# Sharing a bisection's last counts between VectorE and ScalarE, with a planner's new orders, in a hybrid attention layer on eight cores

## Chip, cores and metric

The kernel runs on the 8 cores of one Trainium2 chip, each core on its own 256 of the 2048 positions, without communication. The metric is the device time in microseconds of the slowest core; the median of several executions is compared. Engines: TensorE (PE), VectorE (DVE), ScalarE (ACT), GpSimd (POOL) and SyncE (SP).

## What is computed

One layer with two groups of attention heads, a gated output projection and a LayerNorm. Cut to what matters:

```python
proj = x @ w_in                                   # split into qa, ka, va, ga, qi, ki, wi, qb, kb, vb, gb
score = einsum(w_blk * idx_scale, relu(qi . ki))  # 4 indexer heads; keys after the query's chunk: -inf
_, idx = top_k(score, 256)                        # of 2048 keys, for each query
ya = softmax(qa . ka[idx] * scale - slope * |t - idx|) @ va[idx]      # 8 heads, shared k and v
yb = sliding_window_attention(qb, kb, vb, sinks)  # 2 chunks of 64, ALiBi, learned sinks
y = concat(ya * silu(ga), yb * silu(gb)) @ w_out
x = layer_norm(2 ** 0.25 * x + y)
```

## The kernel before

Each core owns four chunks of 64 queries, chosen so that every core has the same work: slot s sees at most 512 (s + 1) keys. Two slots make a pair of 128 queries: pair 0 reads 1024 keys, pair 1 2048. Products are taken in split form: an operand is rounded on ScalarE (hi) and VectorE or GpSimd subtracts (lo), so that one product is three matmuls.

The stages, in order of time:

- Start. SyncE loads eight pieces of x (x0 to x7), the windows xw and the weights; ScalarE rounds them (round_x, round_w), VectorE and GpSimd make the low parts (split_x, split_w at L1250 and L1241; GpSimd's at L637). GpSimd first issues its constant loads (L622 to L625): numbers and limit, then ident, halves, heads and minus_sink. TensorE runs short warm-up matmuls, number (L934: key positions to all partitions by a matmul with a row of ones, in plain float32), keys and vals per piece of x, weigh, own(0), turn_wi (L1008, which waits for ident and its three neighbours in const_in[0]), own(1) and so on.
- Indexer. Per 512 keys: dots (TensorE), relu_piece in PSUM (ScalarE), index_sum (VectorE, L1298). When a pair's scores are complete, sortable (L1306 to L1308) turns them into int32 that sort like floats and takes the upper 16 bits as keys.
- Top 256 by bisection. 16 steps on the upper 16 bits, then 16 on the lower ones (begin(p, 1) makes these keys). A step counts the keys above a level, tests the count against 256, and moves the level. Pair 0 counts on ScalarE (L836, L839, L841: Sign with an accumulated sum), pair 1 on VectorE (L1329, L1335, L1341), each step behind the one before by a semaphore. Meanwhile TensorE makes the own projections and group B's window attention, which VectorE and ScalarE serve between counts.
- find_level and select (L1347 to L1361) make the mask of the kept keys; above (ScalarE, L845) counts the keys above the level for the ties. scan and scan_max (TensorE; VectorE L1439) give each query's largest logit, place_max (L1454) puts it into qa_ext.
- Attention A. Per slot and 128 keys a unit: logits (L1126 to L1130), exp_a (two Exp for hi and whole), the low part (low_a: GpSimd for slots 0 and 1, VectorE for 2 and 3), values (L1150 to L1159). For slots 2 and 3 the softmax's sum is gathered in prob_sum, one half by VectorE, one by GpSimd (add_a), and turn_sum turns both halves by eight matmuls; spread, share_out and gate_out normalise and gate.
- Output. project_b, project_a and project_lo (all L1190), then residual, norm (with a root on GpSimd) and the stores.

The order of every engine's pieces is a string (SYNC_ORDER, GPSIMD_ORDER, SCALAR_ORDER, TENSOR_ORDER, VECTOR_ORDER), run word by word; each piece waits on semaphores for what it needs, and an engine takes its pieces strictly in that order. The granted clock of TensorE has two levels, 1.2 and 2.4 GHz; a share of 0.5 is the lower one.

Of the kernel before, what the change touches and what calls it, by code (L numbers as in the profile page):

```python
# [28 lines left out]
F32 = mybir.dt.float32  # L29
# [8 lines left out]
P = 128  # L38
# [90 lines left out]

def low_on_pool(s, kt):  # L130
    return s not in SUMMED


def add_on_pool(s, kt):
    return kt % 5 in (1, 3)
# [63 lines left out]
constants split_xw split_x load_w_hi*2 split_x split_w load_w_hi split_w*2 split_x split_xw constants load_w_hi  # L199
constants load_w_hi split_w load_w_hi*2 split_w load_w_hi split_w*2 load_w_hi*3 split_w*2 load_w_hi*2 level_b  # L200
constants split_w level_b load_w_hi*2 split_w*5 level_b constants load_w_hi*2 split_w load_w_hi split_w level_b
split_w load_wo_hi*3 split_yb split_wo*2 load_wo_hi low_a*5 split_wo low_a*3 split_wo low_a*4 load_wo_hi split_wo
load_wo_hi*3 split_wo*3 add_a*11 root*2
# [3 lines left out]
leave_wi hi_ka relu*2 leave_va round_x relu*2 leave_va relu round_x relu hi_ki hi_ka round_x relu*2 count hi_ki relu  # L207
leave_va hi_ka relu count leave_va relu*2 count*4 hi_kb count*2 hi_va leave_vb count hi_va count hi_qb count*2 hi_qb
hi_va count hi_qb count*2 hi_qb count hi_va hi_qa exp_b hi_qa copy_b place_vb exp_b hi_qa count hi_qa count*2 copy_b
count exp_b count*2 silu_b count silu_b count*3 silu_b*2 count*2 exp_b copy_b count*2 silu_a count*2 copy_b round_yb  # L210
silu_a above silu_a*2 exp_a*7 leave_a exp_a*5 above leave_a round_ya exp_a*15 leave_a exp_a*13 leave_a
"""
TENSOR_ORDER = """
warm_up*4 number keys vals keys vals keys vals weigh own turn_wi own keys vals dots*2 keys vals dots*2 keys dots vals
dots keys dots*2 keys dots vals dots vals dots*2 turn_va own*2 turn_va keep_warm own turn_va*2 own*4 window own window
turn_vb turn_b own*2 turn_b mix_b window keep_warm own window own turn_b own*2 mix_b own mix_b own turn_b mix_b own
scan*2 own scan*6 turn_max project_b logits*3 values logits values logits values logits*2 values*2 logits values
turn_sum logits*2 values logits values spread project_b*2 logits values scan values project_b*3 values*2 scan turn_sum
project_b*2 spread scan*3 project_b scan*2 project_b scan*2 project_b scan project_b*2 scan*2 project_a scan project_b
scan project_b scan project_a scan project_a project_b project_a turn_max project_lo project_a logits project_a  # L220
logits*3 project_a*2 values project_lo logits*2 values logits values*3 logits*3 values logits values*2 logits values
logits values logits values logits values logits values logits*2 values logits values*2 turn_sum logits values logits
spread values*2 logits*3 values*2 logits*2 values*3 logits*2 values*2 turn_sum values*2 spread project_a*7 project_lo
project_a project_lo
# [3 lines left out]
sum split_x sum*2 sortable begin sum*2 low_ki low_ka sum*3 low_ka low_ki sum*3 sortable begin count test move count  # L228
low_kb test move count low_va test low_va move count test move count test move low_qb count test low_qb move low_va
count low_qb test move count test move low_qb count low_va test bias_b move low_qa count share_b test bias_b move  # L230
count low_qa test begin move low_qa share_b count test move count test move bias_b count test low_qa move count
share_b test move count test move begin bias_b count test gate_b move count test move count test gate_b move count
test gate_b move count share_b test move count level test move count gate_b test select move scan_max*8 count
place_max test move count test move count test place_max move count test move count test move count test move count
test move count test move share_a count test move level gate_a select share_a scan_max*3 gate_a scan_max*9 split_ya
scan_max*4 place_max residual place_max low_a*2 add_a*2 low_a residual low_a*2 add_a low_a add_a low_a*2 add_a low_a
add_a low_a add_a low_a*2 add_a low_a*2 add_a low_a join_a low_a add_a low_a*2 add_a share_a low_a add_a low_a gate_a
low_a add_a low_a*3 add_a low_a*2 add_a*3 low_a*2 share_a join_a gate_a split_ya norm residual*2 norm
# [26 lines left out]
def core_kernel(nc, x_parts, x_windows, x_own, w_tiles, w_va, w_wi, w_out, sink, ln_g, ln_b, c_numbers, c_limit, c_key_rows,  # L265
                c_query_rows, c_upper, c_power, c_bias, c_ident, c_halves, c_heads, out):
    with ExitStack() as ctx:
# [21 lines left out]
        mask = sb(ctx, "mask", [P, COLS], BF16)  # L289
        wi = sb(ctx, "wi", [P, PAIRS, IH], F32)  # L290
        level = sb(ctx, "level", [P, 2, PAIRS], F32)
        tests = sb(ctx, "tests", [P, 2, PAIRS], F32)
        few = sb(ctx, "few", [P, PAIRS], F32)
        level_up = sb(ctx, "level_up", [P, PAIRS], F32)
        n_above = sb(ctx, "n_above", [P, PAIRS], F32)
# [1361 lines left out]
```

## Time and profile before

| | us |
|---|---|
| median of 3 runs | 337.5 (336.58 to 337.74) |
| profiled execution | 335.65 |
| its span, slowest core (6) | 333.9 |
| spans of the cores | 319.9 to 333.9 |
| busy on core 6: PE / DVE / ACT / POOL | 278.2 / 279.0 / 187.4 / 157.6 |
| chain that ended last: DVE / PE / ACT / DMA / issue | 38% / 30% / 17% / 6% / 5% |
| first count of pair 1 begins, core 6 | 91.5 |
| select(0) begins / last scan of pair 0 ends | 181.9 / 198.0 |
| last count of pair 1 begins / select(1) ends | 223.2 / 240.4 |
| last scan of pair 1 ends / last exp ends | 266.9 / 307.8 |

The span is that of the slowest core, from its first to its last instruction. Busy shares are averages over stages with different limits. A matmul's end is modelled, and a group of lines may mix shapes. What ends a wait is inferred from semaphores.

### The profile page before, as it was taken

What the parts mean: (1) busy time and instruction counts of PE and PEld (TensorE: products, weight loads), DVE (VectorE), ACT (ScalarE), POOL (GpSimd) and SP (SyncE); (2) the same over time, 40 slices, a digit from 0 to 9 for tenths busy, and PEclk for the clock granted to TensorE, in tenths of its full rate; (3) what the DMA queues carried; (4) which work ended last, traced back from release to release, by engine and by line L of the source; (5) the groups of instructions that cost most, each with busy time, mean ns of one, the idle gap of its engine ahead of it and who ended that gap; (6) DMA issues with size and microseconds to landing.
All of it is one profiled execution on the core that took longest, in us unless ns stands there. A gap on an engine that the chain in (4) does not pass through costs nothing.

```text
span 333.9 us, 4580 instructions; the slowest of 8 cores (319.9 to 333.9 us)
## 1 busy us (share of the span) xinstructions
PE 278.2 (83%) x1636; PEld 222.3 (67%) x1636; DVE 279.0 (84%) x421; ACT 187.4 (56%) x362; POOL 157.6 (47%) x117
## 2 busy tenths in 40 slices
PE   8999999797988786897556968879479999998790
PEld 8599898786878785787545835446236766665470
DVE  0459948876999999999998899999988988888466
ACT  1457675499999766899996404634000058956000
POOL 4006695270225765495612257982670017758011
PEclk9779999799999997999796997999778999999558
DMA  7999777400599899957600199202560000000011
GB/s 190 261 323 299 252 214 247 121 1 1 141 227 334 253 317 207 325 154 237 203 2 0 32 328 325 72 1 62 145 234 0 0 2 0 0 1 3 0 63 63
DMA packets 12598, 47.08 MB, mean 141 GB/s; under 512 B 2544, under 2 KB 2560, under 8 KB 10912
## 3 DMA queue, kind: packets, MB, share of 16 engines
q1 hardware_dynamic: 7936, 29.12, 28.2%
q0 software_dynamic: 4640, 17.68, 18.7%
q8 instruction: 13, 0.21, 0.2%
q14 instruction: 9, 0.07, 0.1%
HBM read 46.00 MB, written 1.05 MB: 141 GB/s over the span
## 4 chain that ended last, share of the span: by engine, by line
DVE 38%; PE 30%; ACT 17%; DMA 6%; issue 5%; POOL 1%; SPq 1%; POOLq 0%; DVEq 0%; ACTq 0%
DVE mask L1329 14%; PE psum L917 11%; DMA x_lo_whole<-x_parts 6%; ACT mask L836 6%; PE psum L1190 6%; DVE w_lo L1241 3%; DVE x_lo L1250 3%; PE psum L1150 2%; PE psum L1152 2%; PE psum L1126 2%; PE psum L1127 2%; DVE score L1298 2%; PE psum L1128 2%; DVE score L1357 2%; ACT tests L839 2%
## 5 line engine op out<-in xcount | busy, mean ns | idle before, releaser
L1329 DVE TENSOR_SCALAR_CACHE_REDUCE mask<-key,level 128x2048 bf16<-128x2048 int16 (+1 forms) x32 | 75.0, 2344 | 0.9
L917 PE MATMUL psum<-xw_hi,w_hi 128*128 128x256 f32 (+1 forms) x112 | 35.5, 317 | 3.0 <-DVE kb_lo L1368 1.0
L836 ACT ACTIVATE mask<-key,level 128x1024 bf16<-128x1024 int16 (+1 forms) x32 | 36.7, 1146 | 0.6
L917 PE MATMUL psum<-xw_lo,w_hi 128*128 128x256 f32 (+1 forms) x112 | 34.5, 308 | 0.0
L917 PE MATMUL psum<-xw_hi,w_lo 128*128 128x256 f32 (+1 forms) x112 | 34.4, 307 | 0.0
L873 ACT ACTIVATE prob_hi<-psum 128x512 fp32r<-128x512 f32 x28 | 16.7, 598 | 28.4 <-PE psum L1128 24.8
L637 POOL TENSOR_TENSOR w_lo<-w_lo_whole,w_hi 128x1024 fp32r<-128x1024 f32 x12 | 28.5, 2386 | 5.6 <-DMA w_hi<-w_tiles 5.6
L1250 DVE TENSOR_TENSOR x_lo<-x_lo_whole,x_hi 128x2048 fp32r<-128x2048 f32 x5 | 13.4, 2684 | 15.4 <-ACT x_hi L714 15.4
L917 PEld LDWEIGHTS psum<-xw_hi,w_hi 128*128 128x128 f32 x112 | 22.7, 202 | 5.1 <-issue 3.2
L1127 PE MATMUL psum<-qa_mix,ka_mix 128*128 128x512 f32 x40 | 24.1, 602 | 0.0
L714 ACT ACTIVATE x_hi<-x_lo_whole 128x2048 fp32r<-128x2048 f32 x8 | 15.3, 1912 | 14.2 <-DMA x_lo_whole<-x_parts 14.2
L917 PEld LDWEIGHTS psum<-xw_lo,w_hi 128*128 128x128 f32 x112 | 22.6, 202 | 0.6
L917 PEld LDWEIGHTS psum<-xw_hi,w_lo 128*128 128x128 f32 x112 | 22.6, 202 | 0.6
L1459 DVE TENSOR_TENSOR prob_lo<-psum,prob_hi 128x512 fp32r<-128x512 f32 x28 | 18.6, 684 | 3.0 <-ACT psum L874 2.8
L917 PE MATMUL psum<-ka_ext,qa_ext 128*128 128x512 f32 x48 | 20.0, 453 | 1.3 <-DVE row_top L1439 0.6
L880 ACT ACTIVATE prob<-psum 128x512 f32<-128x512 f32 x12 | 7.2, 598 | 23.7 <-PE psum L1130 16.3
L637 POOL TENSOR_TENSOR xw_lo<-xw_lo_whole,xw_hi 128x2048 fp32r<-128x2048 f32 x2 | 9.2, 4614 | 23.6 <-ACT xw_hi L714 23.6
L637 POOL TENSOR_TENSOR wo_lo_begin<-wo_lo_begin_whole,wo_hi 128x1024 fp32r<-128x1024 f32 x6 | 14.4, 2402 | 11.9 <-DMA wo_hi<-w_out 11.9
L637 POOL TENSOR_TENSOR x_lo<-x_lo_whole,x_hi 128x2048 fp32r<-128x2048 f32 x3 | 13.9, 4626 | 13.0 <-ACT x_hi L714 13.0
L917 PE MATMUL psum<-x_hi,kk_hi 128*128 128x256 f32 x64 | 19.0, 298 | 0.0
L917 PE MATMUL psum<-x_lo,kk_hi 128*128 128x256 f32 x64 | 18.9, 295 | 0.0
L917 PE MATMUL psum<-x_hi,kk_lo 128*128 128x256 f32 x64 | 18.8, 293 | 0.0
(218 smaller groups left out, 887.6 us busy)
## 6 DMA issues: line engine op xcount, KB each, us to landing
x_lo_whole<-x_parts SPq DMA_DIRECT2D x8, 1024.0 KB, 7.4
w_lo_whole<-w_tiles SPq DMA_DIRECT2D x14, 512.0 KB, 7.0
w_hi<-w_tiles POOLq DMA_DIRECT2D x12, 512.0 KB, 7.0
wo_hi<-w_out POOLq DMA_DIRECT2D x8, 512.0 KB, 6.5
late_w_lo_whole<-w_tiles SPq DMA_DIRECT2D x6, 512.0 KB, 6.4
late_w_hi<-w_tiles POOLq DMA_DIRECT2D x6, 512.0 KB, 7.5
wo_lo_begin_whole<-w_out SPq DMA_DIRECT2D x6, 512.0 KB, 10.1
xw_lo_whole<-x_windows SPq DMA_DIRECT2D x2, 1024.0 KB, 12.7
```

The costliest lines, as they stand in the source:

```text
L637: return g.tensor_tensor(lo, whole, hi.bitcast(F32), ALU.subtract)
L714: return nc.scalar.activation(dst, src, ACT.Copy, **kw)
L836: nc.scalar.activation(mask[:, columns(0)], keys, ACT.Sign, scale=-1.0, bias=u, accum_out=tests[:, 0, 0:1]).then_inc(counted[0], 1)
L873: nc.scalar.activation(prob_hi_u, logits, ACT.Exp, scale=HD ** -0.5)
L880: nc.scalar.activation(prob[:, u % 3, :], logits, ACT.Exp, scale=HD ** -0.5)
L917: last = pe.matmul(o, a, b, start=(n == 0), stop=(n == len(triples) - 1))
L1127: pe.matmul(o, ka_mix[:, ks], qa_mix[:, s // 2, :, rows], start=False, stop=False)
L1190: return pe.matmul(psum[:, 4 + 2 * p + m, :], y[:, k % 4, rows], w[:, cols], **flags)
L1241: v.tensor_tensor(lo, whole, hi.bitcast(F32), ALU.subtract).then_inc(w_lo_ok[0], 1)
L1250: v.tensor_tensor(lo, whole, hi.bitcast(F32), ALU.subtract).then_inc(x_lo_ok[0], 1)
L1329: v.tensor_scalar(mask[:, columns(1)], keys, u, None, ALU.is_ge, ALU.add, accum_out=tests[:, 0, 1:2]).then_inc(counted[1], 1)
L1459: v.tensor_tensor(prob_lo[:, u % 4, :], psum[:, logits_bank(s, u), :], prob_hi[:, u % 4, :].bitcast(F32), ALU.subtract).then_inc(a_low[0], 1)
```

## The change

- The counts 23 to 31 of pair 1 are shared by columns: VectorE counts 1280 of the 2048 columns, ScalarE 768 (side_count, a Sign with accumulation, and an Identity that turns it into the number still needed). VectorE's test compares with that number, behind a new semaphore rest_ok.
- sortable(1) runs in two halves of 1024 columns, the first before the last four sums are complete.
- turn_sum is parted: turn_side_sum turns GpSimd's half of the sum, turn_sum VectorE's, for slots 2 and 3. GpSimd adds unit 12 where it added 11 and 13: its units in a slot are 1, 3, 6, 8, 10 and 12.
- number uses float32r operands.
- Short matmuls fill two pauses of TensorE: fill_pause (8) before keys(1), hold_clock (4 and 7) around the last spread.
- GpSimd's four constant loads for const_in[0] come after its first split_xw. The orders of GpSimd, ScalarE, TensorE and VectorE are new; SyncE's is as before. On ScalarE one side stands between each one or two exp_a of slots 0 and 1, copy_b(3) and above(0) are earlier, hi_ki(2) and hi_ka(2) precede relu(4). On VectorE count 22 stands among the scans of pair 0, and both place_max of pair 0 follow the last scan directly. On TensorE project_b's parts are spread differently, and four values of the last slot precede its turn_sum.

```diff
+SHARED = range(23, 32)
+BY_DVE = NK[1] - 768
+BY_ACT = NK[1] - BY_DVE
...
 def add_on_pool(s, kt):
-    return kt % 5 in (1, 3)
+    return kt in (1, 3, 6, 8, 10, 12)
...
 GPSIMD_ORDER = """
-constants split_xw split_x load_w_hi*2 split_x split_w load_w_hi split_w*2 split_x split_xw constants load_w_hi
...
+constants split_xw constants split_x load_w_hi*2 split_x split_w load_w_hi split_w*2 split_x split_xw constants
...
 SCALAR_ORDER = """
...
+silu_a round_yb silu_a*2 side exp_a*2 side exp_a side exp_a*2 side exp_a side leave_a side exp_a side exp_a side exp_a
+side exp_a above exp_a*2 leave_a round_ya exp_a*15 leave_a exp_a*13 leave_a
...
 TENSOR_ORDER = """
...
-logits*3 values*2 logits*2 values*3 logits*2 values*2 turn_sum values*2 spread project_a*7 project_lo
-project_a project_lo
...
+logits values*4 turn_side_sum turn_sum values hold_clock spread hold_clock project_a*4 project_lo project_a*4
+project_lo
...
-            ones_row = sb(first, "ones_row", [1, P], F32)
+            ones_row = sb(first, "ones_row", [1, P], F32R)
...
             def constants(i):
                 if i == 0:
-                    pool.dma_start(numbers[:, :], c_numbers).then_inc(const_in[1], 16)
+                    pool.dma_start(numbers[:, :], c_numbers.bitcast(F32R)).then_inc(const_in[1], 16)
                     pool.dma_start(limit[:, :], c_limit).then_inc(const_in[1], 16)
+                elif i == 1:
                     for dst, src in ((ident[:, :], c_ident), (halves[:, :], c_halves), (heads[:, :, :], c_heads), (minus_sink[:, :], sink)):
                         pool.dma_start(dst, src).then_inc(const_in[0], 16)
...
+            def side_count(i):
+                u = level[:, i // 16, 1:2]
+                if i % 16 == 0:
+                    act.wait_ge(begun[1], i // 16 + 1)
+                else:
+                    act.wait_ge(moved[1], i)
+                keys = (key16_1[:, :] if i < 16 else key16_1[:, :].bitcast(U16))[:, BY_DVE:NK[1]]
+                nc.scalar.activation(mask[:, KO[1] + BY_DVE:KO[1] + NK[1]], keys, ACT.Sign, scale=-1.0, bias=u,
+                                     accum_out=side[:, 0:1]).then_inc(sided, 1)
+                act.wait_ge(sided, i - SHARED[0] + 1)
+
+                nc.scalar.activation(side[:, 1:2], side[:, 0:1], ACT.Identity, scale=0.5, bias=side_below[:, :]).then_inc(rest_ok, 1)
...
+            def fill_pause():
+
+                for _ in range(8):
+                    pe.matmul(psum[0:HD, 1, 0:HD], ones[:, :], ones[:, :], start=True, stop=True)
+
+            def hold_clock(n):
+
+                pe.wait_ge(a_gated, SLOTS - 1)
+                pe.wait_ge(a_low[0], lows_before(SLOTS, 0)[0])
+                pe.wait_ge(a_added[0], adds_before(SLOTS, 0)[0])
+                for _ in range(n):
+                    pe.matmul(psum[0:HD, 0, 0:HD], ones[:, :], ones[:, :], start=True, stop=True)
...
+            def turn_side_sum(s):
...
+                pe.wait_ge(a_added[1], pool_steps(s + 1, 0))
+                for t in range(4):
+                    pe.matmul(psum[:, spread_bank(s), t:t + 1], prob_sum[:, s % 2, 1, P * t:P * t + P], ones[:, 0:1],
+                              start=(t == 0), stop=False)
...
-            def sortable(p):
+            def sortable(p, c):
...
+                dve.wait_ge(sum_step, 4 * (KO[p] + c + 1024) // 512)
...
+                n = BY_DVE if i in SHARED else NK[1]
+                keys = (key16_1[:, :] if i < 16 else key16_1[:, :].bitcast(U16))[:, 0:n]
+                v.tensor_scalar(mask[:, KO[1]:KO[1] + n], keys, u, None, ALU.is_ge, ALU.add,
                                 accum_out=tests[:, 0, 1:2]).then_inc(counted[1], 1)
...
+                enough = float(TOPK)
+                if i in SHARED:
+                    dve.wait_ge(rest_ok, i - SHARED[0] + 1)
+                    enough = side[:, 1:2]
+                v.tensor_scalar(tests[:, 1, 1:2], tests[:, 0, 1:2], enough, 0.5, ALU.is_ge,
                                 ALU.subtract).then_inc(tested[1], 1)
```

## Rows read from the trace of the kernel before

**Rows 1.** Cores: span from first to last instruction and mean granted clock.

```profile
core 2: 319.9 us, clock 0.944
...
core 6: 333.9 us, clock 0.919
```

**Rows 2.** Timeline, core 6, VectorE's last counts: start us, us, engine, line, operation.

```profile
210.69 2.35 DVE L1329 TENSOR_SCALAR_CACHE_REDUCE mask<-key,level 128x2048 bf16<-128x2048 uint16 x1
...
213.52 2.35 DVE L1329 TENSOR_SCALAR_CACHE_REDUCE mask<-key,level 128x2048 bf16<-128x2048 uint16 x1
...
223.15 2.33 DVE L1329 TENSOR_SCALAR_CACHE_REDUCE mask<-key,level 128x2048 bf16<-128x2048 uint16 x1
```

**Rows 3.** DMA issues in 0 to 45 us: queue, count, KB, us to landing.

```profile
xw_lo_whole<-x_windows SPq DMA_DIRECT2D x1, 1024.0 KB, 16.3
...
heads<-c_heads POOLq DMA_DIRECT2D x1, 256.0 KB, 8.5
...
minus_sink<-sink POOLq DMA_DIRECT2D x1, 2.0 KB, 12.3
```

**Rows 4.** Timeline at the start: number, GpSimd's first split_xw, turn_wi.

```profile
11.20 5.17 PE L934 MATMUL psum<-numbers,ones_row 1*128 1x512 f32 x8
...
26.61 4.62 POOL L637 TENSOR_TENSOR xw_lo<-xw_lo_whole,xw_hi 128x2048 fp32r<-128x2048 f32 x1 [21.77 <-ACT xw_hi L714]
...
38.03 0.28 PE L1008 MATMUL psum<-ident,wi_rows 4*128 4x4 f32 x2
```

**Rows 5.** Timeline: VectorE's split of x6 and GpSimd's split_w beside it.

```profile
54.54 4.28 DVE L1250 TENSOR_TENSOR x_lo<-x_lo_whole,x_hi 128x2048 fp32r<-128x2048 f32 x1 [0.81 <-ACT x_hi L714]
...
54.26 2.40 POOL L637 TENSOR_TENSOR w_lo<-w_lo_whole,w_hi 128x1024 fp32r<-128x1024 f32 x1 [2.17 <-DMA w_hi<-w_tiles]
```

**Rows 6.** The same split of x6 on core 2.

```profile
52.18 2.28 DVE L1250 TENSOR_TENSOR x_lo<-x_lo_whole,x_hi 128x2048 fp32r<-128x2048 f32 x1
```

**Rows 7.** Timeline, VectorE: a late sum with its wait, sortable(1)'s first step, count 0.

```profile
76.99 0.75 DVE L1298 SCALAR_TENSOR_TENSOR score<-psum,wi,mask 128x512 f32<-128x512 f32 x1 [1.53 <-ACT psum L768]
...
86.49 1.23 DVE L1306 TENSOR_SCALAR dist<-score 128x2048 int32<-128x2048 int32 x1
...
91.46 2.35 DVE L1329 TENSOR_SCALAR_CACHE_REDUCE mask<-key,level 128x2048 bf16<-128x2048 int16 x1
```

**Rows 8.** Timeline, ScalarE: relu(4) and the wait before it.

```profile
61.91 1.01 ACT L768 ACTIVATE psum<-psum 128x1024 f32<-128x1024 f32 x1 [5.08 <-PE psum L917]
```

**Rows 9.** Waits of VectorE: us in total, times, longest; scan_max on scan.

```profile
DVE unused L1439 <- PE psum L917: 2.6, 4, 0.9
```

**Rows 10.** Groups of ScalarE by form: pair 0's count, its small steps (busy us, mean ns).

```profile
L836 ACT ACTIVATE mask<-key,level 128x1024 bf16<-128x1024 uint16 x16 | 18.3, 1145 | 0.3
...
L839 ACT ACTIVATE tests<-tests,few_below 128x1 f32<-128x1 f32 x32 | 9.4, 295 | 1.0
...
L836 ACT ACTIVATION_READ_ACCUMULATOR mask<-key,level 128x1 f32 x32 | 6.0, 189 | 0.0
```

**Rows 11.** Timeline: place_max(0) on VectorE, the first Exp of units 1 and 2.

```profile
200.34 0.68 DVE L1454 SCALAR_TENSOR_TENSOR qa_ext<-psum,ident 8x512 fp32r<-8x512 f32 x1
...
204.67 0.60 ACT L880 ACTIVATE prob<-psum 128x512 f32<-128x512 f32 x1 [0.58 <-PE psum L1130]
...
205.65 0.60 ACT L880 ACTIVATE prob<-psum 128x512 f32<-128x512 f32 x1
```

**Rows 12.** Timeline, GpSimd: five low_a of slots 0 and 1 in a row.

```profile
205.23 6.59 POOL L667 TENSOR_TENSOR prob_lo<-prob,prob_hi 128x512 fp32r<-128x512 f32 x5
```

**Rows 13.** Chain of waits in the tail: start us, us, what (turn_sum; project_a, project_lo).

```profile
309.42 2.80 PE psum L917 x16
...
317.69 7.28 PE psum L1190 x18
```

**Rows 14.** Busy us by engine, then granted clock, 310 to 324 us, core 6.

```profile
310.00:324.00 14.00, 12.34 (x33) 8.48 (x34) 7.48 (x14) 0.59 (x1) 1.47 (x1) 0.51 0.08 29
```

**Rows 15.** The same on core 0.

```profile
310.00:324.00 14.00, 11.24 (x46) 7.79 (x46) 9.77 (x19) 0.59 (x1) 1.51 (x2) 0.88 0.10 37
```

More of the change, by code:

```diff
@@ L206 @@
 round_x round_w*2 round_x round_wi round_x*2 round_w*2 hi_ka round_x wi_rows round_x hi_qi hi_ki round_x hi_qi hi_ki
[L207 to L210, printed above, removed]
@@ L211 @@
-silu_a above silu_a*2 exp_a*7 leave_a exp_a*5 above leave_a round_ya exp_a*15 leave_a exp_a*13 leave_a
+leave_wi hi_ka relu*2 leave_va round_x relu*2 leave_va hi_ki hi_ka relu round_x relu leave_va round_x relu*2 count
+relu hi_ki hi_ka relu count leave_va relu*2 count*3 hi_va hi_kb count*2 hi_va count*2 leave_vb count hi_qb count*2
+hi_va hi_qb count hi_qb hi_va hi_qb count*3 hi_qa exp_b hi_qa place_vb exp_b hi_qa count*2 copy_b hi_qa count copy_b
+count*2 exp_b silu_b count*3 silu_b count silu_b count silu_b exp_b count*3 copy_b silu_a count*2 copy_b count above
@@ L217 @@
[L217 to L221, printed above, removed]
@@ L222 @@
-logits values logits values logits values logits values logits*2 values logits values*2 turn_sum logits values logits
-spread values*2 logits*3 values*2 logits*2 values*3 logits*2 values*2 turn_sum values*2 spread project_a*7 project_lo
-project_a project_lo
+warm_up*4 number keys vals fill_pause keys vals keys vals weigh own turn_wi own keys vals dots*2 keys vals dots*2 keys
+dots vals dots keys dots*2 keys dots vals dots vals dots*2 own turn_va*2 own*3 turn_va keep_warm own turn_va own*2
+window own turn_vb window own window turn_b own mix_b turn_b own keep_warm window own turn_b own*3 mix_b*2 turn_b own
@@ new lines @@
+mix_b own scan*2 own scan*6 turn_max logits*3 values*2 logits*3 values logits values project_b values logits project_b
+values turn_sum logits project_b values*2 logits project_b spread values scan logits project_b*2 logits values*2 scan
+values project_b turn_sum spread scan project_b scan project_b scan project_b scan project_b scan*3 project_b scan
+project_b scan project_a scan*2 project_b scan project_b project_a scan*2 project_b project_a*3 turn_max project_lo
+logits*3 project_a*2 logits*2 values*2 logits values logits project_a values logits values project_lo logits values
@@ L227 @@
 split_x split_w*2 split_x see split_x split_wi see split_w low_ka split_w split_x low_ki low_qi*2 sum low_ka low_ki
[L228 to L236, printed above, removed]
@@ L237 @@
-add_a low_a add_a low_a*2 add_a low_a*2 add_a low_a join_a low_a add_a low_a*2 add_a share_a low_a add_a low_a gate_a
-low_a add_a low_a*3 add_a low_a*2 add_a*3 low_a*2 share_a join_a gate_a split_ya norm residual*2 norm
+sum split_x sum*2 sortable begin sum*2 low_ki low_ka sum*2 sortable sum low_ka low_ki sum*3 sortable begin count test
+move count test low_va move low_kb count test move count low_va test move count test low_qb move count low_va test
+low_qb move count low_qb test move count test move low_qb count low_va test bias_b move low_qa count share_b test
@@ new lines @@
+bias_b move count test begin low_qa move count share_b test low_qa move count test move count test bias_b move count
+test share_b move low_qa count bias_b test move begin count test gate_b move count share_b test move gate_b count test
+move count gate_b test move count test move count level test gate_b select move scan_max*2 count test scan_max*4 move
+scan_max*2 place_max*2 count test move count test move count test move count test move count test move count test move
+count test move count test move share_a count test move level gate_a select share_a scan_max*2 gate_a scan_max*12
@@ L239 @@
+split_ya scan_max*2 place_max residual place_max add_a low_a*3 add_a low_a add_a low_a*3 add_a low_a add_a residual
+low_a add_a low_a*2 add_a low_a add_a low_a*3 add_a join_a low_a*2 add_a low_a share_a add_a low_a*2 add_a gate_a
+low_a add_a low_a*3 add_a low_a*2 add_a low_a add_a*2 low_a share_a join_a gate_a split_ya norm residual*2 norm
 """
@@ L702, in _ @@
             run(GPSIMD_ORDER, {
-                "constants": (constants, each(5)), "split_x": (split_x, [(m,) for m in range(N_X) if x_on_pool(m)]),
+                "constants": (constants, each(6)), "split_x": (split_x, [(m,) for m in range(N_X) if x_on_pool(m)]),
                 "split_xw": (split_xw, [(1,), (0,)]), "load_w_hi": (load_w_hi, each(KB, N_TILES)),
```

63 lines of the change are left out of this document (34 added, 29 removed).

## The prediction

> **What bounds the kernel now.** I read the cores first: the slowest is core 6, and core 2 runs the same program 14 us shorter at a higher clock [rows 1]. So part of the time is each core's luck of phase, and the metric takes the worst of eight. Next the chain of waits that ended last, by engine (shares in the table above): it passes through VectorE, TensorE and ScalarE in turn, so no engine bounds the whole, its stages do. Then, in order of time, the stretches of the timeline: until 38 us arrivals of x and the splits; to 91 us TensorE, ScalarE and VectorE hand each other dots, relu and sums; to 178 us VectorE counts pair 1 beside ScalarE's counts of pair 0; then select(0), the scans of pair 0 and nine more counts of pair 1 on VectorE alone, 2.83 us from one to the next, the last begun at 223.15 [rows 2]; select(1) and 16 scans to 267 us; 41 us of logits and values with TensorE nearly full; and a tail of short dependent steps. The profiled execution took 335.65 us, 1.75 us more than its span and 1.85 us below the median of the three runs; I work against it and add the 1.85 us at the end.
>
> **The start (a).** Four constant loads (ident, halves, heads, minus_sink) move behind GpSimd's first split_xw. Ahead of it they competed with x and the weights: heads took 8.5 us from issue to landing, minus_sink 12.3 us, the 1 MB of xw 16.3 us [rows 3]. Without them x1, x2 and xw should land some 2 us earlier (heads' 256 KB and 0.1 MB of others at the 0.2 MB per us or less that such short packets get). number in one pass instead of 5.17 us [rows 4] frees TensorE by 2 to 4 us, and fill_pause lies in the pause that this opens before keys(1). So TensorE could be ready for turn_wi near 35.5 us, not 38.03 [rows 4]. But turn_wi waits for all four constants. GpSimd issues them only when split_xw ends (31.2 us now [rows 4], 29 us with xw 2 us earlier), over some 2 us, and by the landings of [rows 3] the last arrives 7 to 12 us after 31 us: 38 to 43 us. Behind turn_wi on TensorE stand own(1), keys(3) and all that follows; GpSimd's next split_x is pushed by under 1 us. I take 38.5 us for turn_wi, no gain. A second effect favours the change: VectorE's split of x6 took 4.28 us because GpSimd's split_w began 0.3 us before it [rows 5], while on core 2 VectorE came first and took 2.28 us [rows 6]. GpSimd's side depends on x5 (earlier now), VectorE's on x6 (not earlier if TensorE is held), so the two should part. The Trainium skill (SBUF — State Buffer, "Who interferes with whom") says that of two such instructions the one that starts first keeps the shared port for its whole length; by that the term is 0 or 2.0 us and nothing between, and the two rows agree. I take plus 1.0 us; ends: minus 5 (last landing at 43 us) and plus 4 (no hold and no collision).
>
> **Keys by halves (b).** sortable(1) stands whole between the last sum and count 0, from 86.49 to 91.46 us [rows 7]. Its first half (2.5 us) moves behind sum 7, where VectorE idles 1.53 us before the next sum [rows 7]; what is too much falls into the smaller waits behind it. The new ScalarE order puts hi_ki(2) and hi_ka(2) into a wait of 5.08 us on TensorE [rows 8], so relu(6) and the sums behind it come about 1 us earlier. Together up to 2.7 us, at least 0 (if the next sums are held by as much as is saved); I take 2.2. The counts that follow are bound by VectorE, and the projections that feed them wait for VectorE, so the stretch moves as a whole.
>
> **Before the last counts (c).** One count of pair 1 moves from ahead of select(0) into the scans; that alone saves nothing. But VectorE's scans wait four times for TensorE, 2.6 us in all over both pairs [rows 9]; copy_b(3) and above(0) come earlier on ScalarE, own(18) and own(19) with them, and the count covers the rest: plus 0.9 us (0 to 1.3).
>
> **The shared counts (d).** VectorE's count of 2048 columns is 2.35 us [rows 2]; of 1280 columns between 1.47 us (in proportion) and 2.35; I take 1.57. ScalarE's count of 1024 columns is 1.145 us [rows 10], of 768 between 0.86 (in proportion) and 1.145; I take 0.93. With the accumulator's read (0.19) and the added Identity (0.295) a side is 1.4 us [rows 10]. On an idle ScalarE a count would come every 1.57 + 0.48 = 2.05 us instead of 2.83: 9 x 0.78 = 7.0 us. ScalarE isn't idle: exp_a stands between the sides in a fixed order, 0.98 us each when nothing waits [rows 11]. VectorE's test now waits for rest_ok; behind it on VectorE stand move, every later count, level and select, and for these wait the scans. I add up ScalarE from side(1): 8 sides x 1.4 + 7 exp x 0.98 + leave_a 0.5 + the last test and move 0.48 = 19.0 us. side(1) itself stands behind exp 0 and 1, which end 4.7 us after the first place_max, as now (201.0 to 205.7 [rows 11]); place_max no longer waits behind a count of 2.35 us and ends near 199.2. So 199.2 + 4.7 + 19.0 = 222.9 us, where now 223.15 + 2.33 + 0.48 = 226.0 [rows 2] stands: plus 3.0 us. Upper end 5 (first logits at full clock). Lower end: GpSimd's low_a gives 1.32 us a unit [rows 12] with splits of w_out between, and the logits three units on wait for values; if the units come every 1.65 us and no test is hidden, 8 x 1.88 + 8 x 1.65 + 3.8 = 32.0 us against 28.0 now (198 to 226): minus 4. I take 3.0, since the exps of [rows 11] follow each other without a gap.
>
> **Scans of pair 1 (e) and the middle (f).** gate_a(1) goes one scan ahead, and project_b(8) no longer stands behind three scans; of VectorE's waits on TensorE [rows 9] I count 0.8 us (minus 1 to 2.6). The 41 us of logits and values hold the same instructions: 0 (minus 1.5 to 1). GpSimd's last add is unit 12 instead of 13; it ends one unit earlier.
>
> **The tail (g).** Now turn_sum waits for GpSimd's and VectorE's last adds, then its 16 short matmuls take 2.80 us, and project_a and project_lo 7.28 us for 18 [rows 13]. These run at half clock: over the 14 us the granted clock is 0.51 on core 6, after TensorE had waited for GpSimd's last add, but 0.88 on core 0 [rows 14, 15]. The change turns GpSimd's half while VectorE still adds (saves 1.4 us), puts values before the wait, and keeps TensorE busy with 22 short matmuls while shares and gates are made; without that cover they cost at most 22 x 0.175 = 3.9 us. If the clock stays up, the projections fall from 0.40 to 0.23 us each, 18 x 0.17 = 3.1 us, and spread by 1 us; but core 0 has most of that already, and VectorE's norm(0) is late next. So 1.4 + 1.1 = 2.5 us; 0 to 6.
>
> **Sum.** 1.0 + 2.2 + 0.9 + 3.0 + 0.8 + 0 + 2.5 = 10.4 us. 335.65 - 10.4 = 325.3, and with 1.85 for the median 327 us.
>
> **Rivals.** A, the handshake eats the sharing: (d) at its lower end, since the exps come at GpSimd's pace. For it: low_a, split_wo and values are one ring; against it: the exps without a gap. Sum 3.4 us, 334 us. B, the tail's clock is not held, so that the change does not do there what it says: (g) 0, 329.5 us; for it: the clock falls now right after a run of values. C, all that depends on phase turns out well (start 3.5, counts 4.5, scans 2, tail 4): 320.5 us; for it: core 2. D, slower: the constants come late. Place: turn_wi's wait. Each us past 38 us moves the whole kernel. It turns the sign when the last lands past 48 us, some 15 us after issue; xw took 16.3 us in this very stretch, heads 8.5 [rows 3]. At 16.3 us after 33.5 us: 11.8 us lost and (a) gone, 340 us. The Trainium skill (SBUF — State Buffer, the box on the "DVE blocks DMA" trap) says that a DMA issued by GpSimd starves while VectorE runs a 2-port instruction; VectorE has hardly begun when they are issued now and is full at 29 us, so by that rule D is likelier. No row here shows such a hold.
>
> **How the numbers follow.** The forecast has 0.48 (323 to 331 us), A 0.18, B 0.11, C 0.14, D 0.09. The likeliest is 327 us. The range takes in A, B and half of C: 320 to 335 us; left out are D and the better half of C. A measurement of this kernel tells 0.3%, 1 us, from no change. Faster: forecast, B, C and most of A, 0.85; the same 0.05; slower 0.10.
>
> **What would show it.** (a) turn_wi's start against 38.0 us and the split of x6 at 2.3 or 4.3 us; (b) count 0 at 2 us before 91.5 plus what (a) gives; (d) the distance of the last counts, 2.05 us in full overlap, 2.4 to 3.4 with exps between, and who ends the test's wait; (c, e) VectorE's waits on TensorE in the scans; (g) the clock after the last exp, and 23.5 rather than 26 us from there to the end. The prediction is wrong if the counts stay at 2.8 us, if turn_wi waits past 43 us, or if the middle 41 us grow.

## The result, and the profile after

The changed kernel takes 332.49 us (median of 4 runs, 330.4 to 334.81), the kernel before 337.62 us on the same chip. The ratio is 0.9864, with a 95% interval of 0.9817 to 0.9911: 5 us faster. The forecast was 10.5 us and 327 us. The time lies inside the stated range of 320 to 335 us, and the gain is just under half of what was forecast. On a second chip the same file gave 330.49 us against 335.72 us, ratio 0.9847 (0.9796 to 0.9898). In some executions the cores of one half of the chip run at a lower clock; ratios leave these out, medians do not, and of a6_sort_whole's profile cores 0 to 3 alone are used where it says so.

Most of what follows rests on one table. It is worked out from the timelines: the time from the start of one instruction to the start (or end) of another, on each of the eight cores of a profiled execution, and then the mean over the cores. "Second chip" is the experiment a5_changed_again. keys(0) is TensorE's first matmul of keys; the last scan is taken to the end of its scan_max on VectorE.

```
stage                                         before   changed   second chip
start to keys(0)                               15.2      13.2       12.9
start to turn_wi                               37.5      39.1       38.6
turn_wi to count 0 of pair 1                   52.0      51.2       50.2
count 0 to level(0)                            87.4      90.2       90.1
level(0) to the last count's end               46.9      42.4       42.2
last count's end to the last scan's end        40.9      40.6       40.5
last scan's end to the last exp's end          40.9      41.3       41.3
last exp's end to the end                      23.6      21.5       21.8
mean span of the cores                        329.3     326.2      324.6
```

So 3.1 us are gained in the mean of the first profile and 4.7 in that of the second, out of some 6.5 us that the last counts and the tail gave. The rest was given back in two places: before turn_wi, and between count 0 and level(0).

The cores of the profiled execution (334.81 us, span 333.0), where before [rows 1] stands:

```profile
core 1: 319.8 us, clock 0.938
...
core 3: 333.0 us, clock 0.912
```

**Start.** Timeline of core 3, now the slowest: number on TensorE, GpSimd's issue of the four constants, turn_wi (start us, us, engine, line, operation; in brackets the idle time before it and what ended it).

```profile
10.64 1.20 PE L963 MATMUL psum<-numbers,ones_row 1*128 1x512 f32 x4
...
28.53 0.57 POOL L640 DMA_DIRECT2D ident<-c_ident  x1
...
30.15 0.55 POOL L640 DMA_DIRECT2D minus_sink<-sink  x1
...
41.44 0.34 PE L1050 MATMUL psum<-ident,wi_rows 4*128 4x4 f32 x2 [5.47 <-DMA minus_sink<-sink]
```

DMA issues of the same core in 0 to 50 us, where [rows 3] stand (count, KB, us to landing):

```profile
heads<-c_heads POOLq DMA_DIRECT2D x1, 256.0 KB, 9.1
ident<-c_ident POOLq DMA_DIRECT2D x1, 64.0 KB, 3.3
...
minus_sink<-sink POOLq DMA_DIRECT2D x1, 2.0 KB, 11.1
```

number fell from 5.17 us [rows 4] to 1.20, and TensorE was ready for turn_wi at 35.97 us. Then it stood for 5.47 us, for 2 KB that turn_wi does not even read: the wait asks for all four loads, and the last to be issued was the last to land. Four cores (2, 3, 6, 7) waited so, for 2.8 to 5.5 us, which is 2.2 us in the mean of the eight. On the other four minus_sink landed after 5.8 to 6.5 us and was in time. On the second chip six cores waited, for 0.5 to 4.5 us.

**The first run of counts to level(0).** Groups of ScalarE from its 17th to its 32nd count of pair 0, core 3 (busy us, mean ns, then the idle time before them and its releaser). First the kernel before, 136.3 to 177.3 us:

```profile
L714 ACT ACTIVATE turned_b<-psum 128x512 f32<-128x512 f32 x2 | 1.2, 589 | 0.0
...
L714 ACT ACTIVATE qa_ext<-psum 64x256 fp32r<-64x256 f32 x2 | 0.8, 380 | 0.0
```

Then the changed kernel, 140.1 to 183.7 us:

```profile
L729 ACT ACTIVATE turned_b<-psum 128x512 f32<-128x512 f32 x4 | 2.4, 592 | 0.1
...
L729 ACT ACTIVATE qa_ext<-psum 64x256 fp32r<-64x256 f32 x2 | 0.8, 380 | 1.4 <-PE psum L946 1.4
```

All other groups of this run are the same in both, within 0.1 us. The new order puts two more copy_b (turned_b) between the counts, and hi_qa(3) (qa_ext), which stood there before too, now waits for TensorE: 1.5 us in the mean of the cores. So the run takes 43.7 us in the mean instead of 41.0. Ahead of the run, count 0 to the end of begin(0,1) took 45.0 us on every core before and takes 45.7 in the mean now; the step from there into the run is 0.5 us shorter. That makes up the 2.8 us of the table. And the waits of VectorE show who sets level(0), in the kernel before (first row) as in the changed one (second), core 3:

```profile
DVE few L1347 <- ACT level L841: 1.4, 1, 1.4
```

```profile
DVE few L1405 <- ACT level L856: 1.1, 1, 1.1
```

VectorE's wait is 1.3 to 1.5 us on the eight cores before and 1.1 on all eight now, and level(0) begins 0.8 us after ScalarE's last count ends, on every core of both kernels.

**The shared counts.** Timeline of VectorE and ScalarE on core 3, where [rows 2] stand:

```profile
206.72 1.54 DVE L1383 TENSOR_SCALAR_CACHE_REDUCE mask<-key,level 128x1280 bf16<-128x1280 uint16 x1
...
208.81 1.55 DVE L1383 TENSOR_SCALAR_CACHE_REDUCE mask<-key,level 128x1280 bf16<-128x1280 uint16 x1
...
211.89 0.21 DVE L1393 TENSOR_SCALAR tests<-tests,side 128x1 f32<-128x1 f32 x1 [1.53 <-ACT side L869]
...
212.38 1.55 DVE L1383 TENSOR_SCALAR_CACHE_REDUCE mask<-key,level 128x1280 bf16<-128x1280 uint16 x1
```

```profile
202.17 0.94 ACT L865 ACTIVATE mask<-key,level 128x768 bf16<-128x768 uint16 x1 [10.18 <-DVE level L1399]
...
210.42 0.94 ACT L865 ACTIVATE mask<-key,level 128x768 bf16<-128x768 uint16 x1
211.25 0.20 ACT L865 ACTIVATION_READ_ACCUMULATOR mask<-key,level 128x1 f32 x1
211.48 0.30 ACT L869 ACTIVATE side<-side,side_below 128x1 f32<-128x1 f32 x1
```

The first side had long been done, so the second count follows after 2.09 us; the third after 3.57 us, because side(1) stands behind two exps. Their lateness goes with the clock: on core 3 the granted clock was 0.56, mostly its lower level, from the first place_max to these exps, while on core 0 it was 1.00 and the same distance is 2.37 us, as on six of the eight cores. Of the eight distances on core 3 the others are 2.08 to 2.21 us, 3.19 (two exps again) and 2.91 (share_a between). Before, five of its eight distances were 2.83 us [rows 2], two 3.53 with a place_max between, and the last 4.65 with share_a between.

**The tail.** A window of 14 us that begins 2.2 us after the last exp, core 6, where [rows 14] stand (busy us by engine, then the granted clock):

```profile
305.30:319.30 14.00, 12.10 (x55) 8.64 (x54) 10.12 (x18) 0.59 (x1) 1.47 (x1) 0.76 0.10 37
```

The clock is 0.76 of full speed instead of 0.51; on core 0 of the kernel before it had been 0.88 [rows 15]. From ya_hi to the last projection the eight cores took 5.8 to 8.7 us before and take 5.8 to 6.1 now.

### The profile page after: what moved, and what is told of

It is laid out like the page before. It is cut to its first block, busy times and chain, and to the rows that moved or that the text cites. A ratio compares the mean times of both kernels' runs of the same rounds, so it can differ in the third digit from the quotient of the medians.

```text
span 333.0 us, 4691 instructions; the slowest of 8 cores (319.8 to 333.0 us)
## 1 busy us (share of the span) xinstructions
PE 276.3 (83%) x1670; PEld 223.5 (67%) x1670; DVE 273.0 (82%) x424; ACT 198.7 (60%) x389; POOL 161.9 (49%) x118
## 4 chain that ended last, share of the span: by engine, by line
PE 29%; ACT 20%; DVE 20%; DMA 14%; POOL 8%; issue 7%; SPq 1%; POOLq 0%; DVEq 0%; ACTq 0%
PE psum L946 13%; ACT mask L851 6%; DMA xw_lo_whole<-x_windows 5%; DVE score L1349 4%; PE psum L1240 4%; DMA minus_sink<-sink 3%; DMA late_w_hi<-w_tiles 3%; DVE mask L1383 2%; DMA x_lo_whole<-x_parts 2%; POOL prob_lo L682 2%; ACT mask L865 2%; PE psum L1170 2%; PE psum L1168 2%; PE psum L1169 2%; ACT tests L854 2%
## 5 line engine op out<-in xcount | busy, mean ns | idle before, releaser
L1383 DVE TENSOR_SCALAR_CACHE_REDUCE mask<-key,level 128x2048 bf16<-128x2048 int16 (+2 forms) x32 | 67.9, 2120 | 1.0
L946 PE MATMUL psum<-xw_hi,w_lo 128*128 128x256 f32 (+1 forms) x112 | 35.1, 313 | 0.0
L946 PE MATMUL psum<-ka_ext,qa_ext 128*128 128x512 f32 x48 | 21.2, 472 | 6.1 <-DVE row_top L1497 3.4
L682 POOL TENSOR_TENSOR prob_lo<-prob,prob_hi 128x512 fp32r<-128x512 f32 x12 | 20.1, 1685 | 9.8 <-ACT prob_hi L909 9.8
L1301 DVE TENSOR_TENSOR x_lo<-x_lo_whole,x_hi 128x2048 fp32r<-128x2048 f32 x5 | 11.4, 2288 | 15.5 <-ACT x_hi L729 15.5
L946 PE MATMUL psum<-xw_hi,late_w_hi 128*128 128x256 f32 x48 | 16.0, 332 | 8.1 <-DVE qa_mix L1450 4.3
L946 PEld LDWEIGHTS psum<-ka_ext,qa_ext 128*128 128x128 f32 x48 | 10.1, 220 | 14.2 <-DVE row_top L1497 5.1
## 6 DMA issues: line engine op xcount, KB each, us to landing
xw_lo_whole<-x_windows SPq DMA_DIRECT2D x2, 1024.0 KB, 12.3
```

The costliest lines, as they stand in the source:

```text
L682: g.tensor_tensor(prob_lo[:, u % 4, :], prob[:, u % 3, :], prob_hi[:, u % 4, :].bitcast(F32), ALU.subtract).then_inc(a_low[1], 1)
L946: last = pe.matmul(o, a, b, start=(n == 0), stop=(n == len(triples) - 1))
L1301: v.tensor_tensor(lo, whole, hi.bitcast(F32), ALU.subtract).then_inc(x_lo_ok[0], 1)
L1383: v.tensor_scalar(mask[:, KO[1]:KO[1] + n], keys, u, None, ALU.is_ge, ALU.add, accum_out=tests[:, 0, 1:2]).then_inc(counted[1], 1)
```

## The experiments

The loss at the start first. Ratios are to the kernel before, run beside each on one chip; stages are means over the cores as in the table. Where the intervals of two kernels overlap, what is said of their difference rests on the stages.

**a1_const_front**: the four loads in front again.

```diff
 GPSIMD_ORDER
-constants split_xw constants split_x ...
+constants*2 split_xw split_x ...
```

> The changed kernel with its four constant loads (ident, halves, heads, minus_sink) back in front of GpSimd's first split. Theory 1 (the loads behind the split hold turn_wi, and number in one pass is what brings keys(0) forward): keys(0) stays near 13.2 us in the mean of the cores, turn_wi starts at 35.5 us in the mean instead of 39.1, and the time falls by some 3.5 us against the changed kernel's 332.5. Theory 2 (the early keys(0) comes from the loads being out of the way): keys(0) goes back to 15.2 us, turn_wi to 37.5, and the time falls by 1.6 us only.

Ratio 0.9801 (0.9689 to 0.9913), 328.68 us. keys(0) stays early, at 12.5 us, so number brought it forward and not the loads. turn_wi comes at 37.2 us: earlier than in the changed kernel, but not 35.5, because in front the loads do hold back xw (ScalarE's rounding of it starts at 23.0 us; 21.9 in the changed kernel). Each theory is half right.

**a2_sink_apart**: turn_wi waits for what it reads, and halves.

```diff
-for dst, src in (ident, halves, heads, minus_sink): ... const_in[0]
+for dst, src in (ident, halves): ... const_in[0]          # waits: 16 * 2
 # with bias_b, after the last dots:
-for dst, src in (bias_b, ka_ext): ... const_in[2]
+for dst, src in (heads, minus_sink, bias_b, ka_ext): ... const_in[2]   # waits: 16 * 4
```

> The changed kernel with heads and minus_sink loaded later, with the constants that wait for the last dots, so that turn_wi waits for ident and halves alone. Theory 1 (turn_wi waits for the last of the four loads, minus_sink, 11.1 us from issue to landing on core 3): turn_wi at 35.6 us in the mean, no wait on a DMA, the time 3.5 us below 332.5. Rival (what holds TensorE there is xw or the splits): turn_wi at 38 us or later, less than 1 us gained.

Ratio 0.98 (0.9727 to 0.9872), 327.99 us; turn_wi at 35.8 us. On core 3 it no longer waits at all:

```profile
35.45 0.28 PE L1050 MATMUL psum<-ident,wi_rows 4*128 4x4 f32 x2
```

The wait for minus_sink, 2.2 us in the mean, was more than the whole loss at the start (1.6 us against the kernel before). Of the 3.3 us gained there against the changed kernel the other 1.1 are not taken apart: this edit also moves the 256 KB of heads out of the stretch, and the profile is from another chip. 1.2 of the 3.3 are given back: count 0 to level(0) is 91.4 us here, with longer waits of VectorE for ScalarE's projections (qb and qa, 1.9 us in all instead of 1.2).

**a12_number_f32**: a2_sink_apart with number in plain float32.

```diff
-ones_row = sb(first, "ones_row", [1, P], F32R); numbers = sb(first, "numbers", [1, L], F32R)
+ones_row = sb(first, "ones_row", [1, P], F32); numbers = sb(first, "numbers", [1, L], F32)
```

> a2_sink_apart with number in plain float32 again, which the profile of before shows as 8 matmuls of 3.7 to 5.2 us together, where the changed kernel has 4 of 1.2 us. Theory 1 (number in one pass brings TensorE to turn_wi some 2 us earlier, once no constant holds it): keys(0) at 15.2 us in the mean of the cores instead of 12.7, turn_wi at 37.5 to 38 us instead of 35.8, the time 1.5 to 2 us above a2_sink_apart's 328.0. Rival (x's arrival or the splits pace the keys, so that the early start is waited away): keys(0) late but turn_wi within 0.7 us of 35.8, the time the same.

Ratio 0.9829 (0.9721 to 0.9937), 330.15 us. keys(0) at 15.2 us and turn_wi at 38.3: theory 1. The float32r operands of number (4 matmuls in the record instead of 8) are worth 2.5 us at turn_wi, once nothing else holds it. In core 0's timeline:

```profile
10.44 3.69 PE L963 MATMUL psum<-numbers,ones_row 1*128 1x512 f32 x8
```

**a5_changed_again**: the changed kernel, unedited, as reference for the next group.

> The changed kernel itself, unedited, beside the other kernels of this group, for what it takes against the kernel before on one chip. Theory 1: the same stages as in the first profile (turn_wi at 39.1 us in the mean of the cores, first count to level(0) 90.2, level(0) to the last count 42.4, last exp to the end 21.5), and a ratio to the kernel before of 0.985 to 0.99. Rival (the 5.1 us of the first measurement were one chip's): a ratio of 0.995 or above, with the stages moved.

Ratio 0.9847; the stages repeat (table above).

**a6_sort_whole**: both halves of pair 1's sortable keys behind the last sum.

```diff
 VECTOR_ORDER
-... low_ka sum*2 sortable sum low_ka low_ki sum*3 sortable begin count ...
+... low_ka sum*3 low_ka low_ki sum*3 sortable*2 begin count ...
```

> The changed kernel with both halves of pair 1's sortable keys behind the last sum, as one block. The forecast (b) said that the halves are worth 2.2 us because the counts move as a whole; by it the time is 2.2 us longer than the changed kernel's. Theory 1 (level(0) starts 0.8 us after ScalarE's last count in every trace, and ScalarE's counts do not wait for VectorE's count 0): count 0 is 1 to 2 us later, VectorE's waits for ScalarE in the counts shrink by as much, and the time is within 0.7 us of the changed kernel's.

Ratio 0.988 (0.984 to 0.992), 331.23 us, 0.7 above the changed kernel on that chip. Taken from cores 0 to 3 alone, sum(4) to count 0 is 25.3 us whole and 23.9 by halves: 1.4 us. The halves shorten the step from the last sum to count 0 by 2.6 us and lengthen the sums by 1.2. Two halves in a row take 5.47 us for this step, where the one block of the kernel before took 5.01, so against that kernel the halves are worth about 1 us. The second part of theory 1 falls: count 0 to level(0) is 90.1 us in both (90.0 and 89.8 on cores 0 to 3), so what the halves save stays saved.

**a3_counts_order**: from count 0 to level(0), all four orders as before.

```diff
 SCALAR_ORDER (VECTOR_, TENSOR_ and GPSIMD_ORDER likewise)
-... count*3 hi_qa exp_b hi_qa place_vb exp_b hi_qa count*2 copy_b hi_qa count copy_b count*2 exp_b ...
+... count hi_va hi_qa exp_b hi_qa copy_b place_vb exp_b hi_qa count hi_qa count*2 copy_b count exp_b ...
```

> The changed kernel, but in the stretch from the first count of pair 1 to level(0) all four engines take their work in the order of the kernel before. Theory 1 (the new orders cost the counts 2.8 us: mean of the cores 90.2 us instead of 87.4, with waits of VectorE on ScalarE): back to 87.4 us, and the time 2.8 us below 332.5. Rival (the counts are longer because they start with fewer weights at hand, whatever the order): stays above 89.5 us, time within 1 us of 332.5.

Ratio 0.9987 (0.9944 to 1.0029), 334.0 us: no gain, against my expectation. But the stage came apart. ScalarE's second run of counts is 41.0 us on all eight cores, as before. The first part, to begin(0,1), is 46.7 us instead of 45.7, so count 0 to level(0) only falls to 89.4. And level(0) to the last count, behind it, is 46.0 us, 3.6 longer than in the changed kernel. VectorE's waits on core 6 after level(0):

```profile
DVE tests L1393 <- ACT side L869: 8.2, 4, 7.6
```

A side stood behind exps whose logits were late on TensorE (ScalarE waited 6.4 us for them on this core). This is rival A, seen in a kernel whose orders do not fit together: one test waited 7.6 us.

**a4_no_share**: all counts of pair 1 whole on VectorE.

```diff
-SHARED = range(23, 32)
+SHARED = range(32, 32)
 SCALAR_ORDER: no side
```

> The changed kernel with all 32 counts of pair 1 whole on VectorE and no sides on ScalarE. Theory 1 (the sharing itself is worth the 4.5 us by which the stretch from level(0) to the last count shrank, 46.9 to 42.4 us in the mean of the cores): the stretch back to 46.5 to 47.5 us, the time 4.5 us above 332.5. Rival (the new orders around the counts gave it, the sharing little): the stretch below 44.5 us, the time less than 2 us above 332.5.

Ratio 0.9977 (0.9935 to 1.0019), 334.43 us. level(0) to the last count is 46.8 us: the 4.4 us of this stage are the sharing. 0.8 us come back in the scans of pair 1. The ratio is 1.3% above that of a5_changed_again, some 4 us, and the mean of the cores over all runs is 327.9 us against 324.4 (the kernel before has 328.6 and 328.5 on the two chips): theory 1.

**a7_no_hold**: no short matmuls while shares and gates are made.

```diff
 def hold_clock(n):
-                for _ in range(n):
+                for _ in range(0):
```

> The changed kernel without the 22 short matmuls (read in the profile as 8 and 14 half matmuls) that TensorE runs while shares and gates are made; their waits stay. Theory 1 (they keep the clock up for the projections): from the last recip to the end 20 us or more in the mean of the cores instead of 18.6, last projections at 0.40 us each on some cores, the time 1 to 2 us longer. Rival (the clock would be up anyway, or the short matmuls themselves delay spread): from recip to the end 18.6 us or less, time the same or shorter.

Ratio 0.9904 (0.9865 to 0.9942), 332.63 us, 2.1 above the changed kernel. In TensorE's groups of the tail on core 6, first the changed kernel:

```profile
L1240 PE MATMUL psum<-wo_hi,ya_hi 128*128 128x512 f32 x8 | 3.5, 438 | 0.2 <-DVE ya_hi L1561 0.2
```

and without the short matmuls:

```profile
L1240 PE MATMUL psum<-wo_hi,ya_hi 128*128 128x512 f32 x8 | 4.5, 558 | 1.9 <-DVE ya_hi L1561 1.9
```

TensorE stands 1.9 us for ya_hi and comes back slower. The same window of that core:

```profile
309.70:323.70 14.00, 11.44 (x32) 7.28 (x31) 8.96 (x17) 0.59 (x1) 1.47 (x1) 0.63 0.10 37
```

ya_hi to the last projection takes 8.0 us instead of 5.8. Half of that is given back: spread is 0.5 us shorter without matmuls ahead of it, and VectorE's norms, late next, end 0.5 us sooner behind the projections. The last exp to the end is 22.7 us instead of 21.8, which is 1.0 us of the 2.1 by which the medians differ.

**a8_run2, a9_gates_later, a10_qb_later, a11_qa_later**: ScalarE's second run shortened, all on a2_sink_apart.

```diff
 SCALAR_ORDER, a11: hi_qa(3) one count later
-... count*2 copy_b hi_qa count copy_b count*2 exp_b ...
+... count*2 copy_b count hi_qa copy_b count*2 exp_b ...
 a8: that, and exp_b(3) ahead of the four silu_b
-... exp_b silu_b count*3 silu_b count silu_b count silu_b exp_b count*3 ...
+... exp_b count*3 exp_b silu_b*2 count*2 silu_b count silu_b count*2 ...
 VECTOR_ORDER, a9: a8, and gate_b(0) to gate_b(2) behind tests 18, 19 and 20
 SCALAR_ORDER, a10: a9, and hi_qb(3) one count later
```

> The kernel with heads and minus_sink loaded later (a2_sink_apart), and in ScalarE's second run of pair 0's counts hi_qa(3) one count later and exp_b(3) ahead of the four silu_b, so that the run has one table load instead of three. Theory 1 (the changed order lengthened this run from 41.0 to 43.7 us, and this sets level(0)): the run takes 38.5 to 40 us, first count to level(0) falls from 91.4 us in a2_sink_apart to 88.5 to 89.5, the time to 325 to 326 from 328.0. Rival (VectorE's own waits set level(0)): the run ends earlier, but level(0) no longer starts 0.8 us behind it, and the time stays above 327.

> a8_run2 with VectorE's gate_b(0) to gate_b(2) two counts later, since there gate_b(0) waited 2.5 to 5.0 us for ScalarE's moved silu_b. Theory 1 (level(0) starts as soon as ScalarE's run of counts and VectorE's counts are both done): gate_b's wait is gone, level(0) starts 0.8 to 1.5 us after ScalarE's last count instead of 4.4, first count to level(0) in the mean of the cores 88.5 to 89.5 us instead of 92.1, the time 325 to 326. Rival (mix_b and the last projections, which wait for the gates, come late for the scans): the wait reappears in the first scans, and the time stays above 327.

> a9_gates_later with one count of ScalarE's first run moved ahead of hi_qb(3), for which ScalarE waited 2.5 to 6.7 us for TensorE. Theory 1 (ScalarE's first run has slack only up to VectorE's begin(0,1), which waits for hi_qb(3) and hi_qa(0)): VectorE's wait for hi_qa(0) (0.9 us in the mean) goes, first count to begin(0,1) 44.5 to 45.5 us, the time up to 1 us below a9_gates_later. Rival (hi_qb(3) itself is needed at once by low_qb(3) and the projections behind it): that stretch 47 us or more, the time 1 us longer.

> a2_sink_apart with hi_qa(3) alone one count later on ScalarE; table loads and gates as in the changed kernel. Theory 1 (each us taken from ScalarE's second run brings level(0) forward until VectorE's own counts are last, which now end 1.1 us ahead): the run takes 42.2 us instead of 43.7, level(0) comes 1.0 us earlier after begin(0,1), 43.5 us instead of 44.6, the time 0.5 to 1.2 us below a2_sink_apart's 328.0. Rival (VectorE waits for something else in that stretch): 44.3 us or more, no gain.

a8: ratio 0.9806 (0.9753 to 0.986), 328.34 us, no better than a2_sink_apart. The run is 42.3 us, not 38.5 to 40, since exp_b(3) and silu_b now wait for TensorE; and level(0) begins 4.4 us behind it: the rival. Waits of VectorE, core 0:

```profile
DVE yt L1479 <- ACT gate_b L813: 5.0, 1, 5.0
```

a9 takes this wait away: ratio 0.9732 (0.9668 to 0.9795), 326.19 us. level(0) begins 0.8 to 1.0 us after ScalarE's last count, and count 0 to level(0) is 88.9 us. a10 gives 327.5 us, ratio 0.9732; count 0 to begin(0,1) is 46.1 us against 46.0, so the two theories are not told apart. a11, the smallest edit: ratio 0.9722 (0.9665 to 0.9778), 325.54 us. The run is 42.4 us, begin(0,1) to level(0) 43.3 instead of 44.6, count 0 to level(0) 89.7 instead of 91.4. The wait for TensorE is gone from the group on core 3:

```profile
L729 ACT ACTIVATE qa_ext<-psum 64x256 fp32r<-64x256 f32 x2 | 0.7, 372 | 0.0
```

1.1 us of it come back behind level(0) (level(0) to the last count 42.9 instead of 41.8), 0.7 of them as waits for sides. a9 and a11 can't be told apart. Both beat the kernel before by 2.7%; by their ratios, taken on different chips, they lie more than one per cent below the changed kernel. a2 and a11 were timed on different chips and their intervals overlap, so the stages carry what is said of the edit.

## Where the prediction held and where it failed

The measured terms, from the first profile and the second, with the forecast in brackets: (a) the start -1.6 and -1.1 (+1.0); (b) turn_wi to count 0 +0.9 and +1.8 (+2.2); count 0 to level(0) -2.8 and -2.6 (nothing, within (b) and (c)); (c, d) level(0) to the last count +4.5 and +4.7 (+3.9 together); (e) +0.3 and +0.4 (+0.8); (f) -0.3 (0); (g) +2.0 and +1.8 (+2.5). What the parting of the splits of x6 gave, the second half of (a), lies behind turn_wi and so in the row of (b).

**(a) failed in sign.** The prediction had the mechanism: turn_wi waits for four loads, and the last lands 7 to 12 us after 31 us. Yet I wrote 38.5 us and no gain. In the mean turn_wi did come near that, at 39.1 and 38.6 us, but the kernel before has 37.5 in the mean, where I set out from the 38.03 of its slowest core: so it was a loss. The load landed at 41.3 us on core 3, and four cores of eight were held, six on the second chip. The value was taken near the early end of 38 to 43, while the metric takes the slowest core; and in the row I had, 2 KB had taken 12.3 us [rows 3]. The early half of the term was right: TensorE would be ready near 35.5 us (35.8 in a2_sink_apart), and number gives 2.5 us (2 to 4 forecast). Rival D named the place and the mechanism, at a size (11.8 us) that it did not reach. The rule from the Trainium skill that I weighed for D (SBUF — State Buffer, the box on the "DVE blocks DMA" trap) is not what these rows show: before, with VectorE hardly begun, minus_sink took 10.4 to 12.3 us on the eight cores, and behind the split, with VectorE at work, 5.8 to 11.5. VectorE's work there was mostly splits (TENSOR_TENSOR), which no row shows to be instructions of that kind, and the traffic beside the loads differed, so this does not test the rule by itself.

**The split of x6** still collides with GpSimd on three cores (4.1 to 4.5 us) and passes on five (2.29), four of which are those that turn_wi held. Before, six of eight collided. The Trainium skill (SBUF — State Buffer, "Who interferes with whom") has the first of the two keep the port to its end; in the sixteen splits there is 2.28 to 2.29 or 3.98 to 4.52 us and nothing between, so the trace agrees.

**(b) was too large.** The first half moved into sums that had less room than the one idle time of 1.53 us that I read [rows 7]: 1.2 of its 2.6 us show up in the sums, and a6_sort_whole puts its worth at 1.4 us, and at about 1 us against the kernel before, not 2.2. That the stretch behind it moves as a whole was right for the halves.

**The step that failed most is a sentence of (b)**: "The counts that follow are bound by VectorE". Up to begin(0,1) that held in the kernel before: from count 0 it took 45.0 us on every core, with no wait of VectorE above 0.25 us. Behind begin(0,1) it did not: level(0) waits for both engines, and the last to come was ScalarE, in the kernel before too (1.4 us on core 3). I read VectorE's full timeline as the bound and priced no instruction that the new ScalarE order moves into the run of counts, though every one there is paid: two copies of 0.59 us and a wait of 1.5 us for TensorE make 2.7 us. The earlier copy_b(3) even stood on the side of the gains, in (c). a3_counts_order brings the run back to 41.0 us, and a11_qa_later takes out the wait alone.

**(c) and (d) were mis-sized low**, by 0.6 to 0.8 us. By a4_no_share (c) gave next to nothing of its 0.9 us, as the stage without sharing takes 46.8 us against 46.9, and the sharing 4.4 to 4.6 us where 3.0 was forecast. Free counts come every 2.09 us (2.05 forecast), and those with two exps between every 2.4 to 4.4 us over the cores (2.4 to 3.4). The first two exps end 3.2 us after the first place_max on six cores, and 4.5 on the two whose logits ran at the lower clock, instead of the 4.7 taken; the upper end had named this. It is ScalarE's side that the test waits for, as said. The 2.83 us that I took for every count before held for five of eight distances only. Rival A did not come, but a3_counts_order shows it is one order away.

**(e)** gave half of its 0.8 us. **(f)** grew by 0.3 us on every core. **(g)** was right within 0.7 us: 1.0 us from the short matmuls (a7_no_hold), and by difference about 1 us from the sums in two parts and the order (the last exp to the last reciprocal takes 3.0 and 3.1 us in the mean instead of 3.7). Rival B, the clock that is not held, did not come.

So the sum missed by 5.7 to 7.3 us in the mean: 2.1 to 2.6 in (a), 2.6 to 2.8 at level(0), 0.4 to 1.3 in (b) and 1.2 to 1.4 in (e) to (g), less 0.6 to 0.8 that (c) and (d) gave above the forecast. That the time still lies in the range is luck: the upper part of the range was made for rival A, in the shared counts, and these came out better than forecast.

Count 0 to begin(0,1) spreads from 44.1 to 47.7 us over the cores of the changed kernel, which costs 0.7 us in the mean. Four cores stand at 44.1 to 44.2 us, without a wait. On the four others VectorE waits 1.0 to 2.5 us for ScalarE's hi_qb and hi_qa, and minus_b takes 1.0 to 1.4 us longer (last section): together 2.4 to 3.5 us, the whole of the spread. What stays open is why hi_qb comes late there. ScalarE's own wait for hi_qb(3) points to the late weights, but no run took these alone.

## What to carry to other kernels

Where two engines run dependent chains side by side, look which of them the joint step waits for, and count every instruction that a new order puts into that chain; a full engine beside it proves nothing. A wait that asks for several loads is as late as the last of them: split it by what the instruction reads before moving the loads. And a chain shared between two engines is only as fast as the queue in which its second half stands.

## What the runs showed of the hardware

A VectorE instruction of four elements per partition can take 1.54 us. On core 3 of the changed kernel minus_b (negating minus_sink; 0.16 us on four of the cores, 1.15 to 1.54 on the others, and 0.16 on all eight cores of the kernel before) ends when GpSimd's split beside it ends (127.54 and 127.51 us); the small test just ahead of it is not held.

```profile
125.11 2.40 POOL L652 TENSOR_TENSOR w_lo<-w_lo_whole,w_hi 128x1024 fp32r<-128x1024 f32 x1 [0.36 <-DMA w_hi<-w_tiles]
```

```profile
125.94 0.14 DVE L1393 TENSOR_SCALAR tests<-tests 128x1 f32<-128x1 f32 x1
126.00 1.54 DVE L1461 TENSOR_SCALAR minus_b<-minus_sink 128x4 f32<-128x4 f32 x1
```

And the landing of one 2 KB load varies from 5.8 to 11.5 us between the cores of one execution. No stage that hangs on one should be planned by its median.
